# Loads moved between the stages of a decoder trunk, a partition shift on TensorE, and ScalarE's copies reordered

### What does this kernel compute?

```python
x += 0.5 * post_norm(swiglu_1(pre_norm(x)))
nq, nkv, ng, dq, dk, dv, mg = split(pre_norm(x) @ w_in)
# NSA: one query, three branches, 8 heads over 2 key heads
ck, cv = gelu(einsum('bnphd,pde->bnhe', blocks_of_64, w1) + b1) @ w2   # compress
p_c = softmax(q ck - slope * dist);  o_c = p_c cv
top = top_k(sum_over_group(p_c), 16)                                  # select
o_s = attention(q, the selected blocks);  o_w = attention(q, last 512 positions)
o_nsa = sigmoid(ng)[0] * o_c + sigmoid(ng)[1] * o_s + sigmoid(ng)[2] * o_w
# DiffAttn: 4 heads, two score maps each
o_d = (softmax(q1 k1) - lambda * softmax(q2 k2)) v
x += post_norm((sigmoid(gA) * (o_nsa @ w_up_nsa) + sigmoid(gB) * (o_d @ w_up_diff)) @ w_out)
x += 0.5 * post_norm(swiglu_2(pre_norm(x)))
```

### What does the change do?

The column tile of the gates is projected first instead of last. Within the projection GpSimd starts the small loads that compress used to start (weights, lambda, three tables, sample queries, new keys, gates); the wait for the last stores of z moves to the merge. The tables of sample_select and sample_attend, and the first three quads of pages, are loaded in compress, which takes other places in SBUF for them; the ring of the DiffAttn pages is addressed one slot on. The move of drop to the upper 64 partitions, a DMA before, is a matmul with the identity and a copy from PSUM. The first head's queries and keys and a table of prompt_diff are loaded at the end of sample_attend; the values, the other tables and the inputs of prompt_nsa are loaded in prompt_diff. Both fills are gone. In prompt_nsa ScalarE copies all jobs of a unit but one in its wide units, and all jobs of the narrow ones, so 152 of 168 where it had 92, and the first batch of each half goes ahead of the exponentials.

```diff
@@ project @@
-    ROW_TILES = list(range(Z_NKV, Z_NKV + 6)) + list(range(Z_DK, Z_DK + 8))
-    PREFETCH_FROM, PREFETCH = 14, 4
+    ORDER = [Z_NG] + list(range(Z_NG))
+    ROW_TILES = [ORDER.index(m) for m in list(range(Z_NKV, Z_NKV + 6)) + list(range(Z_DK, Z_DK + 8))]
+    EARLY_FROM = ORDER.index(Z_MG) + 1
+    PREFETCH_FROM, PREFETCH = 15, 4
...
-                pool.dma_start(G.z[n, 0:cols_of(n), :], z[0:cols_of(n), n % 2, :]).then_inc(z_out[n % 2], 16)
-            for j in range(2):
-                pool.wait_ge(z_out[j], 16 * ((count + 1 - j) // 2))
+                pool.dma_start(G.z[ORDER[n], 0:cols_of(n), :], z[0:cols_of(n), n % 2, :]).then_inc(z_out[n % 2], 16)
+                if n == EARLY_FROM:
+                    for j in range(2):
+                        pool.wait_ge(z_out[j], 16 * ((n + 1 - j) // 2))
+                    for dst, src in G.early_loads:
+                        pool.dma_start(dst, src).then_inc(early_in, 16)
+                    for h in range(NSA_H):
+                        for k in range(3):
+                            pool.dma_start(G.gates_s[h * TS:(h + 1) * TS, :, k],
+                                           G.z[Z_NG, h * 3 + k, ROW0:ROW0 + NS].rearrange("(b t) -> t b", t=TS)).then_inc(gates_in, 16)
+                if n == EARLY_FROM + 4:
+                    pool.wait_ge(gates_in, 16 * N_GATE)
+                    pool.dma_start(G.gates_s[ROWS:P, :, :], G.gates_s[0:ROWS, :, :]).then_inc(gates_in, 16)
...
@@ new helpers, prompt_diff @@
+def load_diff_head(G, sp, h, q, k, head_in):
+
+    sp.dma_start(q[0:HD, 0, :], G.z[Z_DQ + h, 0:HD, 0:SEQ]).then_inc(head_in, 16)
+    sp.dma_start(q[HD:P, 1, :], G.z[Z_DQ + h, HD:P, 0:SEQ]).then_inc(head_in, 16)
+    sp.dma_start(k[:], G.z[Z_DK + h, :, 0:SEQ]).then_inc(head_in, 16)
+
+
+def load_diff_values(G, sp, h, v, values_in):
+
+    sp.dma_start(v[:], G.diff_p[:, 512 + h * VD:512 + (h + 1) * VD].rearrange("(i p) d -> p i d", p=P)).then_inc(values_in, 16)
...
+            load_diff_values(G, sp, 0, v[0], values_in[0])
+            load_diff_head(G, sp, 1, q[1], k[1], head_in[1])
+            load_diff_values(G, sp, 1, v[1], values_in[1])
+            for dst, src in G.prompt_tables:
+                sp.dma_start(dst, src).then_inc(tables_in, 16)
+            load_nsa_inputs(G, sp)
+            for h in range(2, DIFF_H):
+                sp.wait_ge(pv_done, (h - 1) * TILES)
                 j = h % 2
-                sp.dma_start(q[0:HD, j, 0, :], G.z[Z_DQ + h, 0:HD, 0:SEQ]).then_inc(head_in[j], 16)
-                sp.dma_start(q[HD:P, j, 1, :], G.z[Z_DQ + h, HD:P, 0:SEQ]).then_inc(head_in[j], 16)
-                sp.dma_start(k[:, j, :], G.z[Z_DK + h, :, 0:SEQ]).then_inc(head_in[j], 16)
-                sp.dma_start(v[:, j, :, :], G.diff_p[:, 512 + h * VD:512 + (h + 1) * VD].rearrange("(i p) d -> p i d", p=P)).then_inc(head_in[j], 16)
+                load_diff_head(G, sp, h, q[j], k[j], head_in[j])
+                load_diff_values(G, sp, h, v[j], values_in[j])
+            sp.wait_ge(tables_in, 16 * len(G.prompt_tables))
...
+                if i == 0:
+                    pe.wait_ge(values_in[j], g * 16 + 16)
...
-                    dve.wait_ge(head_in[j], g * 64 + 64)
+                    dve.wait_ge(head_in[j], g * 48 + 48)
...
@@ compress @@
+            load(pool, mybir.EngineType.Pool, 1, 2)
+            pool.dma_start(raw, G.z[Z_NG, 0:N_GATE, 0:SEQ]).then_inc(raw_in, 16)
...
+            for q in range(AHEAD):
+                load_nsa_quad(nc, G, pool, 0, q)
...
-            for kind in range(2):
-                part = slice(kind * HD, (kind + 1) * HD)
-                sp.dma_start(w2[part, :], G.cmp_w2[kind]).then_inc(weights_in, 16)
-                sp.dma_start(b1[part, :], G.cmp_b1[kind:kind + 1, :].rearrange("k e -> e k")).then_inc(weights_in, 16)
-            load(sp, mybir.EngineType.SP, 1, 0)
-            sp.dma_start(l[:].rearrange("p a b d -> p (a b d)"), G.lambda_qk.rearrange("(o a) d -> o (a d)", o=1).to_broadcast([P, 4 * HD])).then_inc(l_in, 16)
-            for dst, src in G.shared_tables:
+            for n in range(1, count):
+                load(sp, mybir.EngineType.SP, n, 0)
+            for dst, src in G.sample_tables:
                 sp.dma_start(dst, src).then_inc(tables_in, 16)
-            sp.dma_start(raw[:], G.z[Z_NG, 0:N_GATE, 0:SEQ]).then_inc(raw_in, 16)
-            sp.dma_start(zd[:], G.z[Z_DQ:Z_DQ + DIFF_H, :, cols].rearrange("h p n -> p h n")).then_inc(queries_in, 16)
-            for h in range(KVH):
-                r = Z_NQ * P + h * GRP * HD
-                sp.dma_start(zn[h * HD:(h + 1) * HD, :, :], z_rows[r:r + GRP * HD, cols].rearrange("(g d) n -> d g n", g=GRP)).then_inc(queries_in, 16)
-            load(sp, mybir.EngineType.SP, 2, 0)
-            sp.dma_start(G.new_k[:, 0:DIFF_H, :], G.z[Z_DK:Z_DK + DIFF_H, :, cols].rearrange("h p n -> p h n")).then_inc(keys_in, 16)
-            sp.dma_start(G.new_k[:, DIFF_H:DIFF_H + 2, :], G.z[Z_NKV + 2:Z_NKV + 5:2, :, cols].rearrange("h p n -> p h n")).then_inc(keys_in, 16)
-            for n in range(NSA_H):
-                for k in range(3):
-                    sp.dma_start(G.gates_s[n * TS:(n + 1) * TS, :, k],
-                                 G.z[Z_NG, n * 3 + k, ROW0:ROW0 + NS].rearrange("(b t) -> t b", t=TS)).then_inc(sample_in, 16)
-            for n in range(3, count):
-                load(sp, mybir.EngineType.SP, n, 0)
-                if n == 3:
-                    sp.wait_ge(sample_in, 16 * N_GATE)
-                    sp.dma_start(G.gates_s[ROWS:P, :, :], G.gates_s[0:ROWS, :, :]).then_inc(sample_in, 16)
-            sp.wait_ge(keys_in, 32)
-            sp.wait_ge(tables_in, 16 * len(G.shared_tables))
+            sp.wait_ge(slot_filled, (count - 1) * parts)
+            for q in range(AHEAD):
+                load_diff_quad(nc, G, sp, 0, q)
+            sp.wait_ge(tables_in, 16 * len(G.sample_tables))
...
-            pe.wait_ge(weights_in, 16 * 4)
+            pe.wait_ge(early_in, early)
...
-                dve.wait_ge(l_in, 16)
+                dve.wait_ge(early_in, early)
...
@@ sample_select @@
-        @block.gpsimd
-        def _(pool):
-            for first in range(AHEAD):
-                load_nsa_quad(nc, G, pool, 0, first)
-
-        @block.sync
-        def _(sp):
-            for first in range(AHEAD):
-                load_diff_quad(nc, G, sp, 0, first)
...
+            pe.wait_ge(drop_made, 1)
+            pe.matmul(G.ps[ROWS:P, 5, 0:NB * NBLK], G.ident[0:ROWS, 0:ROWS], G.drop[0:ROWS, :, :].rearrange("r b n -> r (b n)"),
+                      start=True, stop=True).then_inc(drop_moved, 1)
...
-            shift = QT // BLK // 2
-            act.wait_ge(drop_made, 1)
-            act.dma_start(G.drop[ROWS:P, :, 0:NBLK - shift], G.drop[0:ROWS, :, shift:NBLK]).then_inc(drop_moved, 16)
-            act.wait_ge(drop_moved, 16)
...
+            shift = QT // BLK // 2
+            dve.wait_ge(drop_moved, 1)
+            dve.tensor_copy(G.drop[ROWS:P, :, 0:NBLK - shift], G.ps[ROWS:P, 5, 0:NB * NBLK].rearrange("r (b n) -> r b n", b=NB)[:, :, shift:NBLK])
...
@@ sample_attend @@
+            load_diff_head(G, sp, 0, G.q0, G.k0, G.head_in[0])
+            sp.dma_start(*G.causal_table).then_inc(G.causal_in, 16)
...
+            pool.wait_ge(mask_made, STEPS_ALL)
+            pool.memset(G.q0[HD:P, 0, :], 0.0)
+            pool.memset(G.q0[0:HD, 1, :], 0.0)
...
@@ fill is gone; new helpers, prompt_nsa @@
+def load_nsa_queries(G, sp, g):
+
+    z_rows = G.z.rearrange("m p n -> (m p) n")
+    for j in range(2):
+        r = g * HD + Z_NQ * P + j * GRP * HD
+        sp.dma_start(G.nq[j * HD:(j + 1) * HD, g % 2, :], z_rows[r:r + HD, 0:SEQ]).then_inc(G.nq_in[g % 2], 16)
+
+
+def load_nsa_inputs(G, sp):
+
+    load_nsa_queries(G, sp, 0)
+    sp.dma_start(G.nk[:, 0, :], G.z[Z_NKV + 2, :, 0:SEQ]).then_inc(G.nkv_in, 16)
+    sp.dma_start(G.nk[:, 1, :], G.z[Z_NKV + 4, :, 0:SEQ]).then_inc(G.nkv_in, 16)
+    sp.dma_start(G.nv[:, 0, :, :], G.nsa_p[:, 384:512].rearrange("(i p) d -> p i d", p=P)).then_inc(G.nkv_in, 16)
+    sp.dma_start(G.nv[:, 1, :, :], G.kvw[0:SEQ, 128:256].rearrange("(i p) d -> p i d", p=P)).then_inc(G.nkv_in, 16)
+    load_nsa_queries(G, sp, 1)
...
-    ON_ACT = [n == batch[0] for u in range(UNITS) for batch in batches_of(u) for n in batch]
+    ON_ACT = [u % TILES < TILES // 2 or n != FIRST_JOB[u + 1] - 2 for n, (u, job) in enumerate(JOBS)]
...
+            for g in range(2, GRP):
+                sp.wait_ge(win_ready, TILES * (g - 1))
+                load_nsa_queries(G, sp, g)
...
                 early, late = halves(b - 2)
-                if b < UNITS:
-                    exps_selected(b)
-                copies(early)
+                copies(early[:1])
                 if 3 <= b < UNITS + 3:
                     high(b - 3)
                 if b < UNITS:
+                    exps_selected(b)
+                copies(early[1:])
+                copies(late[:1])
+                if b < UNITS:
```

(166 more changed lines are left out.)

31 lines of the change are left out of this document (16 added, 15 removed).

### Where does the old version spend its time?

The page is one execution under the profiler, slowest core; times in us unless marked ns, Lnnn a source line. Parts: engine busy times, 40 slices in busy tenths (PEclk is TensorE's granted clock), DMA queues, the critical chain, the costliest instruction groups (busy, mean ns, idle before and its releaser), DMA issues. The chain is left out here.

```text
span 3921.7 us, 66043 instructions
## 1 busy us (share of the span) xinstructions
PE 3301.2 (84%) x25730; PEld 2998.8 (76%) x25730; DVE 1580.3 (40%) x3235; ACT 1045.3 (27%) x2028; POOL 526.0 (13%) x623
## 2 busy tenths in 40 slices
PE   3999999982899995578899686777975799999994
PEld 3999999981899995456666464554973799999994
DVE  5233332336111103446566565556325333323335
ACT  3112211212111110034444354444323222112211
POOL 2000000002000002133334005542001100000001
PEclk7999999996999997789999897988988899999997
DMA  2111111101545426489899201000540111111111
GB/s 82 44 34 53 43 39 46 43 16 73 133 138 152 130 74 186 151 321 352 328 359 363 85 16 38 7 1 3 173 140 1 54 48 43 46 40 43 48 32 46
DMA packets 289852, 394.32 MB, mean 101 GB/s; under 512 B 32309, under 2 KB 223542, under 8 KB 289574
## 3 DMA queue, kind: packets, MB, share of 16 engines
q1 hardware_dynamic: 259366, 310.04, 24.8%
q0 software_dynamic: 22832, 75.06, 5.3%
q10 hardware_dynamic: 7440, 6.42, 0.5%
HBM read 348.18 MB, written 47.27 MB: 101 GB/s over the span
## 5 line engine op out<-in xcount | busy, mean ns | idle before, releaser
L424 PE MATMUL ps<-f_hh,f_wh 128*128 128x364 f32 x2112 | 696.2, 330 | 81.3 <-DVE f_wl L369 81.3
L424 PE MATMUL ps<-f_hl,f_wh 128*128 128x364 f32 x2112 | 696.0, 330 | 0.0
L424 PE MATMUL ps<-f_hh,f_wl 128*128 128x364 f32 x2112 | 695.8, 329 | 0.0
L424 PEld LDWEIGHTS ps<-f_hh,f_wh 128*128 128x128 f32 x2112 | 398.2, 189 | 83.0 <-issue 83.0
L424 PEld LDWEIGHTS ps<-f_hl,f_wh 128*128 128x128 f32 x2112 | 398.5, 189 | 0.0
L424 PEld LDWEIGHTS ps<-f_hh,f_wl 128*128 128x128 f32 x2112 | 398.4, 189 | 0.0
L626 PE MATMUL ps<-pj_hh,pj_wh 128*128 128x364 f32 (+1 forms) x936 | 309.3, 330 | 72.4 <-DVE pj_wl L595 72.4
L369 DVE TENSOR_TENSOR f_wl<-f_raw,f_wh 128x1024 fp32r<-128x1024 f32 x132 | 157.2, 1220 | 506.6 <-ACT f_wh L343 485.3
L444 PE MATMUL ps<-f_uh,f_wl 128*128 128x364 f32 x1056 | 348.1, 330 | 0.0
L444 PE MATMUL ps<-f_ul,f_wh 128*128 128x364 f32 x1056 | 346.1, 328 | 0.0
L444 PE MATMUL ps<-f_uh,f_wh 128*128 128x364 f32 x1056 | 345.5, 327 | 0.0
(11 more groups left out here) (365 smaller groups left out, 5362.1 us busy)
## 6 DMA issues: line engine op xcount, KB each, us to landing
dpage<-cache_diff_kv SPq DMA_DIRECT2D x256, 512.0 KB, 7.8
f_raw<-ffn_w SPq DMA_DIRECT2D x132, 512.0 KB, 4.0
npage<-cache_nsa_kv POOLq DMA_DIRECT2D x256, 128.0 KB, 6.0
z_scratch<-pj_z POOLq DMA_DIRECT2D x38, 546.0 KB
pages<-cache_nsa_kv SPq DMA_DIRECT2D x160, 128.0 KB, 2.9
pj_raw<-w_in SPq DMA_DIRECT2D x38, 512.0 KB, 4.4
mu_gate<-z_scratch SPq DMA_DIRECT2D x16, 546.0 KB, 4.7
pages<-cache_nsa_kv ACTq DMA_DIRECT2D x48, 128.0 KB, 4.9
```

The source lines that it names most:

```text
L424: last = pe.matmul(G.ps[:, s + c, 0:CH], w[a][:, j % 3, k * P:(k + 1) * P], h[b][:, k, c * CH:(c + 1) * CH], start=(k == 0 and n == 0), st ...
```

### What were the times without the change?

| what | value |
|---|---|
| median of 3 runs | 3921.2 us (3921.16 to 3924.28) |
| the profiled execution's own time | 3923.22 us |
| its span in the trace | 3921.7 us |
| TensorE busy | 3301.2 us, 84% of the span |
| VectorE busy | 1580.3 us, 40% |
| ScalarE busy | 1045.3 us, 27% |
| GpSimd busy | 526.0 us, 13% |
| mean DMA rate | 101 GB/s |

### What did the forecast say?

TensorE was taken as the busiest engine, standing still at stage starts until first operands come. Gains of 17 + 4 + 8 + 3 + 17 + 9 + 15 = 73 us off 3921 gave 3848 us, range 3812 to 3884.

### Faster or slower?

The edit saved 3.5% of the run time.

The changed kernel took 3780.2 us, median of 4 runs (3777.4 to 3786.1), against 3921.2 us (3910.0 to 3924.3) of the kernel before: a ratio of 0.9647 with a 95% interval of 0.9625 to 0.967. The profiled execution has a span of 3776.6 us, 145.1 us less than before.

The account below looks back on a forecast made before the run.

Parts of the forecast that it names:

- the projection's end no longer waits for its stores: End of the projection: it no longer waits for its last stores, counted as 4 us gained.
- compress without the bias load and with less ahead of its pages: Compress: of 12.1 us behind a bias load and 37.9 us behind unturned pages, 17 us would go.
- no fill ahead of sample selection: Start of sample selection: of 10.6 us of delay behind the fill, 8 us would go.
- first pages early, the shift without a DMA: Sample selection's term: earlier first pages and a shift without a DMA would gain 3 us more.
- prompt DiffAttn's operands already there: Prompt DiffAttn: with queries and keys already there, 17 us of waits of 19.2 and 7.6 us would go.
- prompt NSA's operands already there: Start of prompt NSA: of a 12.8 us wait for values, 9 us would go; bias tables must still be made.
- the copies in prompt NSA: Prompt NSA: a batch of copies ahead of exponentials should halve TensorE's 47.7 us of waits; 15 us counted.
- The feared way to a slower kernel: ScalarE limits prompt NSA, small loads delay projection stores, pages still limit compress: about 3940 us; chance of slower 0.05.

### Why the direction was right and the time wrong

The prediction was 3848 us with a range of 3812 to 3884; the kernel took 3780. Faster was right, the size was not. The main cause of the measured gain is the order of ScalarE's copies in prompt NSA together with their share: put into the kernel before by themselves they brought it from 3925.5 to 3838.4 us, and taken out of the changed kernel they left it at 3868.9 us.

The sum, point by point, against the lengths between the starts of the stages in the two traces:

| step of the prediction | forecast us | measured us |
|---|---|---|
| the projection's end no longer waits for its stores | 4 | 0 there; 5.1 at its start |
| compress without the bias load and with less ahead of its pages | 17 | about 10 (18.7 less the fill's 8.5) |
| no fill ahead of sample selection | 8 | 8.5 |
| first pages early, the shift without a DMA | 3 | 8.8 |
| prompt DiffAttn's operands already there | 17 | 13.4 (the first head's wait went from 19.2 to 5.8) |
| sample attention itself, in no term | 0 | 6.2 |
| prompt NSA's operands already there | 9 | 9.6 |
| the copies in prompt NSA | 15 | 83.3 |

Each measured length is from one execution, and stages with the same code differed by up to 6 us between traces; the miss in the total turns on the last row.

**The copies: mis-sized by a factor of more than five.** I argued that putting a batch ahead of the exponentials halves TensorE's 47.7 us of waits, and that 60 more copies put 32 us on ScalarE, and so counted 15 us. The waits did not halve, they went to 0.3 us, and the 27.8 us of further work cost nothing that can be seen. The price of the work was the wrong price. Before the change ScalarE was busy for 170.8 of the 357 us and stood for another 150.1 us in front of exponentials whose minima VectorE had not made yet; VectorE itself waited 87.1 us there for TensorE's scores, and TensorE 47.7 us for copies that ScalarE had further down its program. That is a ring, not a load: with the copy ahead of the exponential it opens (the 150.1 us became 4.1), and ScalarE's own idle time pays for the copies. How much of the 150.1 us was the ring, and how much was idle time that cost nothing, the traces do not separate. I read only TensorE's list of waits; ScalarE's, in the same trace, had the 150 us.

In the kernel before, a copy whose source was turned at about 2601.5 us began at 2604.79, behind two exponentials, although ScalarE was idle until 2602.49. The Trainium skill, "TensorE: Matmul & The Clock Gate", section "Architectural detail: the array is 16× 32×32, not 1× 128×128", says that ScalarE's and VectorE's queues are strict first in, first out. The trace agrees.

Neither half does all of it alone. With the new loads and the new order, but every second copy on VectorE, 24.8 us of TensorE's waits ended at VectorE's copies (3823.2 us); with 152 of 168 copies on ScalarE but the old order, 50.6 us ended at ScalarE's (3861.7 us, not clearly apart from the 3868.9 us with neither). Order first is worth about 46 us. The share then brings about 36 us more, down to the 3787 us that the changed kernel would take beside these runs, by its ratio of 0.9647 to the 3925.5 us of the kernel before.

**The clock: a term that was missing.** The prediction held no term for TensorE's clock, and so put it at nothing. In prompt NSA the same matmuls were busy for 277.8 us before and 246.1 us after, 31.7 us less, while the granted clock, as a share of the full 2.4 GHz, went from 0.88 to 0.95. The level shows in single instructions. In the kernel before, prompt NSA began after 12.8 us of standing still, at a clock of 0.50, which is the 1.2 GHz level:

```profile
2366.00:2376.00 10.00, 5.75 (x28) 3.61 (x28) 4.26 (x40) 5.12 (x24) 3.46 (x5) 0.50 0.05 11
2376.00:2381.00 5.00, 3.84 (x16) 2.23 (x14) 3.76 (x21) 1.95 (x7) 5.00 (x3) 0.50 0.00 0
```

and its transposes of the window's probabilities there lasted (duration ns minimum/median/maximum, first and last start):

```profile
L1853 PE MATMUL ps<-ident,pn_probs_w x4: 417/417/417, 2380.1 to 2380.8; 128*128 128x128 f32 x2, 128*64 128x128 f32 x2
```

In the changed kernel a stretch of 68 us ran at a clock of 1.00, the 2.4 GHz level, and the same transposes lasted:

```profile
L1868 PE MATMUL ps<-ident,pn_probs_w x76: 272/273/328, 2375.9 to 2434.3; 128*128 128x128 f32 x60, 128*64 128x128 f32 x16
```

417 ns against 273. The start of the stage is not where the two kernels differ: over the first 20 us the clock was 0.55 before and 0.58 after. Of the stretches of 20 us behind it, 4 of 17 ran at 1.00 before and 11 of 13 after. The clock rose with the idle time gone, also where no load was moved (0.96 in prompt NSA with the new copies in the kernel before). How much of the 31.7 us is the clock, and how much is that the profile models the ends of overlapping matmuls, was not separated.

**The loads: right in sum, partly by luck.** 58 us were forecast for them; the traces give 145.1 - 83.3 = 61.8 us, and with the new loads and the old copies the kernel took 56.6 us less than before. In the parts, misses cancelled:

- At the start of compress, the 12.1 us that ended at the bias load did not go: after the change the same place has a wait of 12.2 us for the first turned pages. Two waits had stood side by side and the profile names the one that ended last: before, VectorE's second copy of pages ended at 1497.26 us, and the first matmul began at 1497.61. The projection's end, where 4 us had been counted from no row, gained nothing: from its last matmul to VectorE's first copy in compress it was 7.9 us before and 9.2 after, without the wait for the stores; what fills that time is not shown. What compress did gain came later, from VectorE's wait for pages (39.1 us before, 30.3 after).
- The projection's first matmul is 5.1 us earlier. Its first tile is now the narrow one of the gates, and TensorE's wait for the first split weights fell from 72.4 to 68.4 us; the prediction had no term for that. That the narrow tile is the reason is argued, not shown, and in the other traces the start was 3.5 to 4.7 us earlier with the new loads, and 1.8 with the old ones.
- The shift of the mask and the earlier first pages were priced too low, at 3 us together. Before, the shift was a DMA, issued while the first quads of pages were in flight (DMA share 0.77 from 1660 to 1700 us), and the next stage could begin only behind it (start us, us, engine, line):

```profile
1672.83 0.73 ACTq L1152 DMA_DIRECT2D drop<-drop  x1
1684.43 1.38 POOL L1323 MEMSET sa_new_v<- 128x1536 f32 x1 [15.60 <-POOLq L55]
```

After, it is two matmul records and a copy:

```profile
1648.27 1.97 PE L1152 MATMUL ps<-drop,ident 64*64 64x512 f32 x2 [2.04 <-DVE drop L1207]
1650.27 0.66 DVE L1210 COPY drop<-ps 64x480 f32<-64x480 f32 x1 [2.06 <-PE ps L1152]
1651.80 1.38 POOL L1338 MEMSET sa_new_v<- 128x1536 f32 x1 [59.44 <-POOLq L55]
```

From the issue to the next stage's first work it was 11.6 us and is 3.5 us, which is 8.1 of the 8.8 us. This comes from the two traces. The change also loads those quads earlier, and no run took the shift by itself, so the two are not separated.

The feared way to a slower kernel, ScalarE as the limit of prompt NSA, did not show even with the old order: with 152 copies there the kernel took 3861.7 us, no more than the 3868.9 us with 92. Nor did the small loads hold up the projection, which took 502.8 us before and after.

### What carries over to other kernels?

When an engine waits for another's copy, look at what the copying engine waited for, in the list of its own waits: if it was idle in front of an instruction whose input comes from the first engine, the two may stand in a ring, and the order of its program can be worth more than the work it adds (here 83.3 us of the stage, against 27.8 us more of copies). Price such a change by the waits that the ring holds on both engines, not only by the busy time that it moves. And a wait that ends at one load can hide the next one behind it: before counting it as won, ask what else had to be there at that moment.

### What did the runs show of the hardware that had not been expected?

After a move of a 120 KB mask from the lower to the upper partitions by DMA, issued while page loads were in flight, the next stage's first work began 11.6 us from the issue; with identity matmuls of 1.97 us and a copy of 0.66 us in its place, and the pages loaded earlier, it began after 3.5 us.

In the kernel before, 31 waits for copies of at most 2.4 us each in 357 us went with a mean granted clock of 0.88. In the changed kernel two stretches of 68 us (from 2372 and from 2508 us), with 5.4 and 5.7 us of waits each, ran at 1.00.
